# Routing in another order, row adds of the last expert at chunks 28 to 35, and tokens of experts 1 to 7 read as rows from device memory

### Which function is being tuned?

```python
def moe_swiglu(h, w_router, w_gate_up, w_down):
    t = h.reshape(B * S, D)
    logits = (t @ w_router).astype(F32)
    top_v, top_i = lax.top_k(logits, 2)
    gates = jax.nn.softmax(top_v, axis=-1)
    combine = jnp.sum(jax.nn.one_hot(top_i, 8, dtype=F32) * gates[..., None], axis=1)
    out = jnp.zeros_like(t)
    for e in range(8):
        out = out + combine[:, e:e + 1] * swiglu(t, w_gate_up[e], w_down[e])
    return out.reshape(B, S, D)

h = h + moe_swiglu(rms_norm(h, o_norm2), o_router, o_exp_w_gate_up, o_exp_w_down)
```

### What does the change do?

The router's chain is reordered. ScalarE copies the turned logits ahead of the first weight split. `hn` is made without the factor 1/rms, half of it on GpSimd and half on VectorE; `perm` carries the factor instead. The ranks come from two matmul instructions and one VectorE operation; the gates and the zeroing of the sum banks are done after `perm`, as is the split of chunk 0. The places are computed ahead of expert 0, not in the last expert. The normed rows (`hs_rows`, ScalarE) are written by four indirect transfers of GpSimd to `x_rows` in device memory, which is zeroed early in the kernel; for each of experts 1 to 7 a transfer at chunk 24 reads 128 rows of it to `x_sb`, and eight TensorE transposes (`turn_x`) stand where the gather stood. The four row adds of the last expert stand at chunks 28, 30, 32 and 35 in place of 38 to 41, and the copy of `permT` one chunk earlier.

```diff
...
@@ -193,6 +197,8 @@
 
         y_sb = area(2048, DM)
         y_got = area(12324, NT * 2, DM)
+        x_sb = area(3840, DM)
+        hs_rows = area(4864, NT, DM)
         perm = area(3072, NT, P)
         permc = area(3328, NT, P)
         permT = area(3584, NT, P)
...
@@ -356,6 +363,8 @@
                         load(base + c, src, e * PER_E + (base + c))
                         if c == 12:
                             save_rows(e, base)
+                        if c == 24:
+                            load_rows(e, base)
                         c += 1
 
             def save_rows(e, base):
@@ -363,6 +372,13 @@
                 p = (base - N_MOE) // (NE * PER_E)
                 sp.wait_ge(S["y_done"], e + (p * (NE + 2) + 1))
                 sp.dma_start(y_rows[bass.ds(e * P, P), :], y_sb[:, :]).then_inc(S["y_saved"], 16)
+
+            def load_rows(e, base):
+
+                p = (base - N_MOE) // (NE * PER_E)
+                sp.wait_ge(S["g_ps"], e + (p * NE + 1))
+                sp.wait_ge(S["x_put"], 16 * 2 * NT * (p + 1))
+                sp.dma_start(x_sb[:, :], x_rows[bass.ds(e * P + P, P), :]).then_inc(S["x_sb_in"], 16)
 
             def store(p):
 
@@ -416,6 +432,11 @@
             gp.wait_ge(S["norm_add"], 1)
             inverse_root(rqk, rqk, "norm_root")
             head_root(1, 16, 8)
+            gp.memset(gain[:, BLK:DM], 0.0).then_inc(S["x_zero"], 1)
+            gp.wait_ge(S["x_zero"], 1)
+            for half in range(2):
+                gp.dma_start(x_rows[0:(NE + 1) * P, half * BLK:(half + 1) * BLK].rearrange("(b p) d -> p b d", p=P),
+                             gain[:, BLK:DM].unsqueeze(1).to_broadcast([P, NE + 1, BLK])).then_inc(S["x_zeroed"], 16)
             head_root(2, 0, 4)
             head_root(3, 4, 4)
             norm(1)
@@ -433,21 +454,38 @@
                 head_root(4 + w, 16 - 16 * w, 16)
 
             gp.wait_ge(S["o_done"], H0 + H1)
+            gp.wait_ge(S["x_zeroed"], 32)
             gp.dma_start(gain[:, :], a["o_norm2"][0:1, :].to_broadcast([P, DM])).then_inc(S["gain_in"], 16)
+            gp.wait_ge(S["gain_in"], 16)
+            for t in range(NT):
+
+                gp.wait_ge(S["h_ready"], 8 + t + 1)
+                gp.tensor_tensor(hn[:, t, 0:BLK], h[:, t, 0:BLK], gain[:, 0:BLK], ALU.mult).then_inc(S["hg_done"], 1)
             norm(3)
 
+            def put_rows(p):
+
+                gp.wait_ge(S["place_done"], p + 1)
+                gp.wait_ge(S["rows_scaled"], NT)
+                if p == 1:
+                    gp.wait_ge(S["x_sb_in"], 16 * NE)
+                for i in range(2 * NT):
+                    gp.indirect_dma_start(x_rows[:, :], bass.IndirectOffsetOnAxis(ap=spot[:, i:i + 1], axis=0),
+                                          hs_rows[:, i % NT, :], None).then_inc(S["x_put"], 16)
+
             def fetch_rows(p):
 
-                gp.wait_ge(S["place_done"], p + 1)
                 gp.wait_ge(S["y_saved"], 16 * NE * (p + 1))
                 for i in range(2 * NT):
                     gp.indirect_dma_start(y_got[:, i, :], None, y_rows[:, :],
                                           bass.IndirectOffsetOnAxis(ap=place[:, i:i + 1], axis=0))\
                         .then_inc(S["yg_in"], 16)
+            put_rows(0)
             fetch_rows(0)
             gp.wait_ge(S["flag_done"], 1)
             over = gp.value_load(flag[0:1, 0:1], min_val=0, max_val=NE)
             with gp.If(over > 0):
+                put_rows(1)
                 fetch_rows(1)
 
 
@@ -885,11 +923,12 @@
             m.then_inc(S["lg_ps"], 1)
 
             pe.wait_ge(S["route_done"], 1)
-            pe.matmul(bank[2][:, 0:8], cst(C_US), lg[:, 0, :], start=True, stop=True)
-            pe.matmul(bank[2][:, 8:16], cst(C_ONE), lg[:, 0, :], start=True, stop=False)
-            pe.matmul(bank[2][:, 8:16], cst(C_US), lg[:, 1, :], start=False, stop=True)
-            pe.matmul(bank[2][:, 16:24], cst(C_ONE), lg[:, 0, :], start=True, stop=False)
-            pe.matmul(bank[2][:, 16:24], cst(C_ONE), lg[:, 1, :], start=False, stop=True).then_inc(S["rank_ps"], 1)
+            pe.matmul(bank[2][:, 0:16], cst(C_US), lg.rearrange("p t e -> p (t e)"), start=True, stop=False,
+                      skip_group_check=True)
+            pe.matmul(bank[2][:, 8:16], cst(C_ONE), lg[:, 0, :], start=False, stop=True,
+                      skip_group_check=True).then_inc(S["rank_ps"], 1)
+            pe.matmul(bank[0][:, 16:24], cst(C_ONE), lg[:, 0, :], start=True, stop=False)
+            pe.matmul(bank[0][:, 16:24], cst(C_ONE), lg[:, 1, :], start=False, stop=True).then_inc(S["total_ps"], 1)
 
             def gather(done):
 
@@ -898,6 +937,14 @@
                     b = bank[1 + 2 * (kc // 4)][:, (kc % 4) * P:(kc % 4 + 1) * P]
                     for t in range(NT):
                         m = pe.matmul(b, hn[:, t, kc * P:(kc + 1) * P], perm[:, t, :], start=(t == 0), stop=(t == 1))
+                m.then_inc(S["g_ps"], 1)
+
+            def turn_x(n):
+
+                pe.wait_ge(S["x_sb_in"], 16 * n)
+                for kc in range(KC):
+                    m = pe.transpose(bank[1 + 2 * (kc // 4)][:, (kc % 4) * P:(kc % 4 + 1) * P],
+                                     x_sb[:, kc * P:(kc + 1) * P], ident)
                 m.then_inc(S["g_ps"], 1)
 
             def scatter(i):
@@ -973,11 +1020,13 @@
                             m = pe.transpose(bank[7][:, t * P:(t + 1) * P], permc[:, t, :], ident)
                         m.then_inc(S["permT_ps"], 1)
                 if not final:
-                    gather(e + (p * NE + 2))
+                    turn_x(e + (p * NE + 1))
                 down(ES - 1)
 
+            pe.wait_ge(S["hg_done"], NT)
+
             def expert_pass(p):
-                gather(p * NE + 1)
+                gather(p + 1)
                 with pe.Fori(0, NE - 1) as e:
                     experts(p, e, False)
                 experts(p, NE - 1, True)
@@ -999,6 +1048,7 @@
             return bank[2 + i // 4][:, (i % 4) * P:(i % 4 + 1) * P]
 
 
+        ADD_AT = [28, 30, 32, 35]
         U_LAST = [3] + [4 * (j + 1) + 2 * (j - 1) - 1 for j in range(1, ES)]
 
 
@@ -1022,7 +1072,7 @@
                     else:
                         act_e.wait_ge(S["h_ready"], 4 * (r - 1) + 2 * half + t + 1)
                     cs = slice(half * BLK, (half + 1) * BLK)
-                    act_e.activation(hn[:, t, cs], h[:, t, cs], ACT.Square,
+                    act_e.activation((sq1 if r == 3 else hn)[:, t, cs], h[:, t, cs], ACT.Square,
                                      accum_out=ss[:, r, 2 * half + t:2 * half + t + 1]).then_inc(S["sq_done"], 1)
 
             def turned(r, tb, half, norm_at=None, both=(0, 1)):
@@ -1243,9 +1293,9 @@
                     k = N_MOE + p * NE * PER_E + c
                     split_at(k, e * PER_E + k, e * (16 * PER_E // RAW) + 16 * (k // RAW + 1))
 
-            split_expert(0, 0, 0, False)
             act_e.wait_ge(S["narrow_ps"], 2)
             act_e.activation(turned_small[0:NE, :], bank[6][0:NE, 0:TOK], ACT.Copy).then_inc(S["narrow_done"], 1)
+            split_expert(0, 0, 0, False)
             act_e.wait_ge(S["lg_done"], 1)
             act_e.activation(g2[:, :, 0:1], g2[:, :, 1:2], ACT.Exp).then_inc(S["g_exp"], 1)
 
@@ -1291,6 +1341,11 @@
                 for c in range(1 if p == 0 else 0, SPL):
                     split_expert(p, 0, c, False)
                 gathered(p * NE + 1)
+                if p == 0:
+                    act_e.wait_ge(S["hg_done"], NT)
+                    for t in range(NT):
+                        act_e.activation(hs_rows[:, t, :], hn[:, t, :], ACT.Copy, scale=rstd[:, 6 + t:7 + t])\
+                            .then_inc(S["rows_scaled"], 1)
                 with act_e.Fori(0, NE - 1) as e:
                     experts(p, e, False)
                 experts(p, NE - 1, True)
@@ -1792,19 +1847,13 @@
 
             mean_square(3)
 
-            for b in (4, 5):
-                m = dve.memset(bank[b][:, :], 0.0)
-            m.then_inc(S["y_zero"], 1)
-            link(dve.memset(rank[:, :, :], -1.0))
-            link(dve.memset(comb[:, :, :], 0.0))
-
             dve.wait_ge(S["gain_in"], 16)
+            for t in range(NT):
+
+                dve.tensor_tensor(hn[:, t, BLK:DM], h[:, t, BLK:DM], gain[:, BLK:DM], ALU.mult)
+
+            dve.wait_ge(S["lg_ps"], 1)
             dve.wait_ge(S["root_done"], 4)
-            for t in range(NT):
-                dve.scalar_tensor_tensor(hn[:, t, :], h[:, t, :], root(3, t), gain[:, :],
-                                         ALU.mult, ALU.mult)
-
-            dve.wait_ge(S["lg_ps"], 1)
             for t in range(NT):
                 m = dve.tensor_scalar(lg[:, t, :], bank[1][:, 8 * t:8 * t + 8], root(3, t), None, ALU.mult)
             link(m)
@@ -1812,39 +1861,52 @@
                 m = dve.max(m8[:, 8 * t:8 * t + 8], lg[:, t, :])
             link(m)
             for t in range(NT):
-                dve.max_index(idx8[:, t, :], m8[:, 8 * t:8 * t + 8], lg[:, t, :])
```

(102 more changed lines are left out.)

### What did one profiled run look like?

The page is one execution under the profiler, slowest core; times in us unless marked ns, Lnnn a source line. Parts: engine busy times, 40 slices in busy tenths (PEclk is TensorE's granted clock), DMA queues, the critical chain, the costliest instruction groups (busy, mean ns, idle before and its releaser), DMA issues.

```text
span 1530.6 us, 20552 instructions
## 1 busy us (share of the span) xinstructions
PE 1473.3 (96%) x7665; PEld 1256.6 (82%) x7665; DVE 1193.2 (78%) x1003; ACT 993.5 (65%) x850; POOL 47.2 (3%) x34
## 2 busy tenths in 40 slices
PE   7997989999998789999999999999999999999997
PEld 7887879999886678888888888888888888888785
DVE  4857666555668478888888888888888888898986
ACT  4744245444557367777777777768777777777773
POOL 1020000000030000000000000000000000000100
PEclk9998999999999999999999999999999999999999
DMA  9540135555553169999999999999999999999993
GB/s 339 169 137 1 56 110 193 188 195 186 170 194 111 42 247 390 366 343 394 375 338 384 364 357 377 382 363 350 382 368 349 389 361 345 390 376 337 376 393 146
DMA packets 196051, 433.66 MB, mean 283 GB/s; under 512 B 7026, under 2 KB 29780, under 8 KB 195876
## 3 DMA queue, kind: packets, MB, share of 16 engines
q1 hardware_dynamic: 194996, 430.12, 77.9%
q0 software_dynamic: 1008, 2.91, 0.5%
HBM read 427.76 MB, written 5.24 MB: 283 GB/s over the span
## 4 chain that ended last, share of the span: by engine, by line
PE 92%; DVE 4%; ACT 1%; issue 1%; DMA 0%; SPq 0%; POOL 0%; DVEq 0%; ACTq 0%
PE bank L478 28%; PE bank L480 28%; PE bank L479 28%; PE bank L900 2%; PE bank L717 2%; PE bank L945 2%; DVE w_lo L1323 1%; PE bank L464 1%; DMA raw<-in_e_w_in_dram 0%; ACT w_hi L1012 0%; DVE att_s L1401 0%; ACT arena L1228 0%; PE bank L632 0%; ACT x_hi L1036 0%; DVE arena L1631 0%
## 5 line engine op out<-in xcount | busy, mean ns | idle before, releaser
L1323 DVE TENSOR_TENSOR w_lo<-raw,w_hi 128x2048 fp32r<-128x2048 f32 x402 | 919.7, 2298 | 224.5 <-ACT w_hi L1012 224.0
L1012 ACT ACTIVATE w_hi<-raw 128x2048 fp32r<-128x2048 f32 x402 | 769.6, 1917 | 301.9 <-PE bank L480 301.8
L478 PE MATMUL bank<-w_hi,x_hi 128*128 128x512 f32 x1120 | 441.9, 395 | 7.1 <-DVE x_lo L1889 2.7
L480 PE MATMUL bank<-w_lo,x_hi 128*128 128x512 f32 x1120 | 436.4, 390 | 0.0
L479 PE MATMUL bank<-w_hi,x_lo 128*128 128x512 f32 x1120 | 435.7, 389 | 0.0
L478 PEld LDWEIGHTS bank<-w_hi,x_hi 128*128 128x128 f32 x1120 | 210.4, 188 | 50.0 <-issue 4.4
L480 PEld LDWEIGHTS bank<-w_lo,x_hi 128*128 128x128 f32 x1120 | 210.2, 188 | 44.4
L479 PEld LDWEIGHTS bank<-w_hi,x_lo 128*128 128x128 f32 x1120 | 210.5, 188 | 41.8
L478 PE MATMUL bank<-w_hi,a_hi 128*128 128x512 f32 x536 | 210.1, 392 | 3.3 <-DVE a_lo L1902 3.3
L479 PE MATMUL bank<-w_hi,a_lo 128*128 128x512 f32 x536 | 209.4, 391 | 0.0
L480 PE MATMUL bank<-w_lo,a_hi 128*128 128x512 f32 x536 | 209.4, 391 | 0.0
(11 more groups left out here) (319 smaller groups left out, 914.6 us busy)
## 6 DMA issues: line engine op xcount, KB each, us to landing
raw<-in_o_exp_w_gate_up_dram SPq DMA_DIRECT2D x224, 1024.0 KB, 6.8
raw<-in_o_exp_w_down_dram SPq DMA_DIRECT2D x112, 1024.0 KB, 6.6
raw<-in_e_ffn_w_gate_up_dram SPq DMA_DIRECT2D x22, 1024.0 KB, 5.1
raw<-in_e_w_in_dram SPq DMA_DIRECT2D x14, 1024.0 KB, 12.3
raw<-in_o_w_qkv_dram SPq DMA_DIRECT2D x12, 1024.0 KB, 5.1
raw<-in_e_ffn_w_down_dram SPq DMA_DIRECT2D x11, 1024.0 KB, 4.9
raw<-in_e_w_out_dram SPq DMA_DIRECT2D x4, 1024.0 KB, 5.0
raw<-in_o_w_out_dram SPq DMA_DIRECT2D x4, 1024.0 KB, 5.0
```

What stands on the lines that cost most here:

```text
L478: pe.matmul(dst, lhs[0], rhs[0], start=first, stop=False, skip_group_check=True)
L480: return pe.matmul(dst, lhs[0], rhs[1], start=False, stop=final, skip_group_check=True)
L1012: act_e.activation(w_hi[:, k % SPL, :], raw[:, k % RAW, :], ACT.Copy).then_inc(S["hi_done"], 1)
L1323: dve.tensor_tensor(w_lo[:, k % SPL, :], raw[:, k % RAW, :], w_hi[:, k % SPL, :].bitcast(f32), ALU.subtract).then_inc(S["lo_done"], 1)
```

### How fast was the old version?

| | us |
|---|---|
| median of 3 runs | 1531.95 |
| lowest and highest | 1531.82 to 1534.55 |
| the profiled execution | 1532.35 |
| its span in the profile | 1530.6 |
| PE busy | 1473.3 (96%) |
| DVE busy | 1193.2 (78%) |
| ACT busy | 993.5 (65%) |
| POOL busy | 47.2 (3%) |
| expert stage (first expert product to the end) | 547.1 to 1530.6 |

### Faster or slower?

New time over old: 1.002, so close to no change.

The changed kernel takes 1534.91 us (median of 20 runs, 1533.68 to 1536.69) against 1532.12 us before (20 runs, 1530.26 to 1534.55): ratio 1.002, 95% interval 1.0014 to 1.0026. It is slower by about 2.8 us. The profiled execution took 1534.59 us, with a span of 1532.7 us.

A forecast was written before the change was run, and what follows sets the result against it. TensorE was taken to bound the expert stage, so only work removed from its sequence pays. Gains of 3.2 + 1.5 + 1.7 + 0.7 = 7.1 us from 1531.95 gave 1524.8 us, within 1519 to 1529.5.

The forecast's parts named there:

- a boundary gains 0.45 us, not 2.6 us, since the product still waits for a_lo behind ScalarE's weight split: Between experts: transposes free 2.6 us, but a_lo ends at 662.47; 0.45 us gained at each of 7 boundaries, 3.2 us.
- what idle time costs: At boundaries TensorE waits from 660.6 to 662.6, no clock loss named; before expert 0 longer idle may lower the clock.
- expert 0 starts 2.3 us earlier, 1.5 us net: Before expert 0: gather some 5 us earlier, VectorE work ahead of x_lo, first product 2.3 us earlier; 1.5 us net.
- the last expert gains 1.7 us from the places and 0.7 us from the adds: Last expert: moving the places removes the w_lo stall, 1.7 us; moved row adds and a copy give 0.7 us net.
- the 7.1 us forecast as gained: Whole kernel: boundaries 3.2, start of expert 0 1.5, last expert 1.7 and 0.7 us, taken off 1531.95 us.
- The way named as the strongest to a slower time, weights delayed by the row traffic: Expert stage: added row reads and writes delay weights 1.4 us per expert, about 1535 us; chance of slower 0.06.

### Why was the prediction wrong?

**Main cause.** The change was slower because the eight transposes are too short to cover the wait for a_lo: TensorE stands idle 1.98 us at each of seven boundaries between experts, and at six of them its clock then falls to 1.2 GHz. About eight matmuls behind the wait follow each other by 0.43 us in place of 0.23, which costs 1.58 us each time (122.53 us from expert to expert where the clock fell, 120.95 us where it did not), 9.5 us in all. With eight dummy matmuls in the wait, which shorten nothing else, the clock held at all seven boundaries, the interval was 120.91 us and the kernel took 1527.36 us; with sixteen dummy transposes 1525.03 us; the change alone takes 1534.91 us. Read in windows of 0.5 us, the fall comes some 0.2, 0.5, 0.9 and 1.2 us behind the first down product at the first four boundaries, not at all at the fifth, and 0.1 and 0.4 us behind it at the last two. The Trainium skill, page "TensorE: Matmul & The Clock Gate", section "What's actually happening", has the gate look at TensorE's activity on a clock of its own that the kernel doesn't set, so that the point of transition moves; six falls, each at another distance, and one escape after seven equal waits agree with that. Nothing else seen sets the fifth boundary apart, where the wait was 1.98 us as well; that it escaped is taken for luck.

**Step: a boundary gains 0.45 us, not 2.6 us, since the product still waits for a_lo behind ScalarE's weight split.** Right: 0.43 us (121.38 to 120.95 us at full clock). With the copy of a_hi moved ahead of ScalarE's weight split the interval was 119.91 us, the idle time 0.99 us, and the kernel took 1519.59 us: it was that order that held a_lo back.

**Step: what idle time costs.** This is the step that failed. The forecast made seven new waits of 2 us and counted only their length; a lower clock behind them it put at nothing, without a reason, though it allowed for one before expert 0. The runs showed 1.58 us for each of six, 9.5 us in all, against 3.2 us forecast as gained. In the kernel before, 2.67 us idle ahead of expert 0 had left the clock at 2.4 GHz (granted clock 1.00 from 547 to 551 us), but behind the 3.27 us ahead of its last down product it fell (0.69 from 1514 to 1518 us). One wait of each kind made no case that seven of 2 us were free.

**Step: expert 0 starts 2.3 us earlier, 1.5 us net.** The first product came 4.3 us earlier, of which 0.9 us was there already at the router's product, ahead of the reordered chain. The lower clock behind 5.87 us of idle time took more than allowed for: from the first product to the first boundary it is 118.07 us in place of 115.95, and with the 0.43 us that the boundary gains the lower clock took 2.55 us. Net of both, the routing gained 3.4 - 2.55 = 0.8 us, where 1.5 us was forecast. VectorE's order was foreseen: two weight splits (4.47 us) stand ahead of x_lo, and they, not the router, set the start.

**Step: the last expert gains 1.7 us from the places and 0.7 us from the adds.** Right in sum: from the last boundary to the last down product it is 122.57 us in place of 123.27, and 1.58 us of that is the lower clock at its beginning, so 2.3 us were gained. The stall of 1.7 us on w_lo is gone, the last wait for a_lo went from 3.27 to 2.47 us, and the adds at chunks 28 to 35 made TensorE wait for nothing.

**The sum.** At the last down product the profiled executions are 2.47 us apart. The pieces: 0.9 (before the routing) + 0.8 + 7 x 0.43 + 2.3 = 7.0 us gained, 6 x 1.58 = 9.5 us lost: 2.5 us slower. So near to the 7.1 us forecast as gained, the 7.0 us are in part luck. Their first 0.9 us lie ahead of the reordered chain, where the profiled executions of one and the same code differ by over 3 us (an earlier product starts at 508.60 us in one and at 512.25 us in another), and nothing shows that the change made them. Without them, and without the falls at the boundaries, the change gains some 6.1 us.

**The way named as the strongest to a slower time, weights delayed by the row traffic, was not it.** With the gather put back and all rows still written and read, the interval was 121.50 us (121.38 before, one transpose more), and the kernel took 1529.33 us, ratio 0.998 (0.9971 to 0.999). The transfers of gate and up weights land later (7.4 us, 6.8 before), but the six buffers cover it. The routing order, the places and the adds together are thus worth having (2.7 us below the 1532.0 us of the kernel before), and the transposes too, once the wait is gone.

What stays open: whether 2 us of idle time would make the clock fall without twelve transposes ahead of it. The nearest case is the wait ahead of the last down product, behind four transposes only: 2.47 us idle in the change and 3.27 us in the kernel before, and the clock fell behind both. And the medians give 7.5 us for the fill with matmuls where six falls would give 9.5. The mean granted clock says that falls are the rule in the change: 0.980 to 0.983 in all its 20 runs, against 0.985 to 0.990 in 15 runs of the kernel before. In four of the six runs with the dummy matmuls it was 0.987, against 0.989 in the profiled one, so part of the difference is more time at the lower clock in those runs; where in the kernel it lay is not shown.

### What carries over to other kernels?

When work is removed from TensorE, ask what it was covering: the next product may wait for another engine, and here a wait of 2 us cost its own length and, with the lower clock behind it, 1.6 us more. Look at the spacing of the matmuls behind each new wait and at the granted clock in windows of a few us, since the slices of the page show 9 through the whole expert stage. A wait that is already there and has such a fall behind it is a warning. First move the producer (here one copy on ScalarE, 15 us less than the change alone); where it can't be moved, unused work in the wait can be better than none: here it took 7.5 to 9.9 us off.

### What did the runs show of the hardware?

- Idle time of 1.98 us, after twelve transposes, was followed by 1.2 GHz in six of seven cases; 0.98 to 0.99 us, after the same transposes, in none of seven; 2.47 and 3.27 us after four transposes, in the last expert of the change and of the kernel before, in both; 2.67 us before expert 0 in the kernel before did not bring it, and 5.87 us there in the change did. The Trainium skill, page "TensorE: Matmul & The Clock Gate", section "Why this matters for your kernels", advises against longer gaps between bursts of matmuls to avoid drops in mid-kernel. The gaps of 5.87 and 3.27 us agree with it, and here gaps shorter than it warns of, 1.98 us, did it as well.
- Here transposes held the clock as matmuls did: sixteen of them in the wait, 1.91 us, kept it at 1.00 at all seven boundaries.
- Four indirect writes of rows in expert 0, and reads of 0.5 MB per expert beside weights at some 370 GB/s, delayed TensorE by nothing that the intervals show (121.50 us with them and one more transpose, 121.38 without).
